# Order and places of the last modulation items in a streamed decoder block

**Trace summary.** The page is one execution under the profiler, slowest core; times in us unless marked ns, Lnnn a source line. Parts: engine busy times, 40 slices in busy tenths (PEclk is TensorE's granted clock), DMA queues, the critical chain, the costliest instruction groups (busy, mean ns, idle before and its releaser), DMA issues.

```text
span 349.5 us, 4617 instructions; the slowest of 8 cores (346.7 to 349.5 us)
## 1 busy us (share of the span) xinstructions
PE 321.3 (92%) x1899; PEld 191.4 (55%) x1899; DVE 154.8 (44%) x273; ACT 91.3 (26%) x176; POOL 12.1 (3%) x13
## 2 busy tenths in 40 slices
PE   5969999999999999989999899999997999995756
PEld 0437787776667933474359679984336533321212
DVE  4344647774998663369544366133133111100002
ACT  2551324323365732352330511111301100000000
POOL 0100000200000030005000000000000000000000
PEclk9996999999999999999999998999998799999998
DMA  7999999999999999999999699999999999999993
GB/s 191 316 321 346 344 339 348 283 360 319 327 348 343 339 348 339 341 350 330 339 324 317 220 309 345 334 349 332 342 353 349 337 354 313 313 342 347 336 292 134
DMA packets 17225, 112.81 MB, mean 323 GB/s; under 512 B 2183, under 2 KB 2823, under 8 KB 4276
## 3 DMA queue, kind: packets, MB, share of 16 engines
q1 hardware_dynamic: 16992, 112.20, 95.8%
q10 hardware_dynamic: 212, 0.32, 0.4%
HBM read 112.18 MB, written 0.33 MB: 322 GB/s over the span
## 4 chain that ended last, share of the span: by engine, by line
PE 72%; DMA 23%; ACT 2%; DVE 1%; issue 1%; SPq 1%; ACTq 0%; DVEq 0%
DMA wraw<-in_stream 23%; PE ps L1387 17%; PE ps L1337 11%; PE ps L1338 10%; PE ps L1339 10%; PE ps L1439 3%; PE ps L1323 2%; PE ps L1299 2%; PE ps L1575 2%; PE ps L1450 1%; PE ps L1409 1%; PE ps L1647 1%; PE ps L1533 1%; PE ps L1420 1%; PE ps L1605 1%
## 5 line engine op out<-in xcount | busy, mean ns | idle before, releaser
L1337 PE MATMUL ps<-uhi,wparts 128*128 128x512 f32 (+1 forms) x96 | 36.8, 384 | 3.1 <-DVE ulo L945 3.1
L974 DVE COPY ybuf<-ps 128x512 f32<-128x512 f32 x13 | 9.0, 692 | 66.8 <-PE ps L1387 65.3
L1387 PE MATMUL ps<-wraw,ust 128*64 128x512 f32 x160 | 37.0, 596 | 0.0
L1338 PE MATMUL ps<-ulo,wparts 128*128 128x512 f32 (+1 forms) x96 | 34.7, 362 | 0.0
L1339 PE MATMUL ps<-uhi,wparts 128*128 128x512 f32 (+1 forms) x96 | 34.7, 361 | 0.0
L1387 PE MATMUL ps<-wraw,hdn 128*64 128x512 f32 x112 | 27.0, 615 | 8.2 <-DMA wraw<-in_stream 8.2
L1387 PE MATMUL ps<-wraw,u 128*64 128x512 f32 x128 | 30.4, 612 | 2.7 <-DMA wraw<-in_stream 2.7
L896 DVE TENSOR_TENSOR wparts<-wraw,wparts 128x512 fp32r<-128x512 f32 x40 | 28.2, 732 | 6.3 <-ACT wparts L670 6.1
L670 ACT CAST wparts<-wraw 128x512 fp32r<-128x512 f32 x40 | 23.2, 618 | 24.3 <-DMA wraw<-in_stream 12.3
L1337 PEld LDWEIGHTS ps<-uhi,wparts 128*128 128x128 f32 x96 | 18.4, 192 | 14.6 <-issue 11.4
L1387 PEld LDWEIGHTS ps<-wraw,ust 128*64 128x64 f32 x160 | 11.5, 136 | 19.9 <-issue 19.9
(11 more groups left out here) (291 smaller groups left out, 505.8 us busy)
## 6 DMA issues: line engine op xcount, KB each, us to landing
wraw<-in_stream SPq DMA_DIRECT2D x101, 1024.0 KB, 19.8
xT<-in_xT SPq DMA_DIRECT2D x4, 512.0 KB, 8.0
wraw<-in_stream SPq DMA_DIRECT2D x4, 512.0 KB, 32.3
wraw<-in_stream SPq DMA_DIRECT2D x1, 768.0 KB, 26.8
stage<-toeplitz_rows SPq DMA_DIRECT2D x4, 96.0 KB, 21.0
wraw<-in_stream SPq DMA_DIRECT2D x1, 256.0 KB, 24.7
out_own<-obuf SPq DMA_DIRECT2D x2, 128.0 KB, 1.8
cst<-in_cst SPq DMA_DIRECT2D x1, 230.0 KB, 3.9
```

The costliest lines, as they stand in the source:

```text
L974: V.tensor_copy(ybuf[:, e % 2, :], ps[:, BANKS[b], :]).then_inc(y_copied, 1)
L1337: T.matmul(o, ah, bh, start=start, stop=False)
L1338: T.matmul(o, ah, bl, start=False, stop=False)
L1387: last = T.matmul(ps[side * OWN:(side + 1) * OWN, BANKS[b], :], st[:, row if k0 is None else k0 + k, :], wraw[q][:, c0:c0 + PN], start=row ...
```

**Old kernel.**

| what | before |
|---|---|
| time, median of 3 runs | 351.08 us (350.82 to 352.15) |
| the profiled execution | 351.18 us, span 349.5 us |
| PE busy | 321.3 us (92%) |
| DVE busy | 154.8 us (44%) |
| ACT busy | 91.3 us (26%) |
| HBM read | 112.18 MB, 322 GB/s over the span |
| chain that ended last | PE 72%, DMA 23%, ACT 2%, DVE 1% |
| PE idle before the hdn products (L1387), on the stream | 8.2 us |
| PE idle before the ust products (L1387) | 0.0 us |

**Computes.**

```python
ada = silu(c) @ w_ada + b_ada                     # w_ada 1024 x 6144
shift1, scale1, gate1, shift2, scale2, gate2 = split(ada, 6)
u = rms_norm(x) * (1 + scale1) + shift1
aq, ak, av, mq, mk, mv, mo, mi, mf, gates = split(u @ w_in)
y_att = dilated_attention(aq, ak, av) @ w_att_out # 3 groups of 4 heads
h = mlstm(mq, mk, mv, mi, mf)                     # 8 heads
y_ml = (rms_norm(h) * sigmoid(mo)) @ w_ml_out
g_att, g_ml = split(sigmoid(gates), 2)            # "ga", "gb"
x = x + gate1 * ((g_att * y_att + g_ml * y_ml) @ w_out)
u2 = rms_norm(x) * (1 + scale2) + shift2
out = x + gate2 * (square(relu(u2 @ w_ff1)) @ w_ff2)
```

**Patch.** Five modulation items now stand in a row ahead of the items mv0 and mv1 (before: two there, three behind item at). LATE gets one place more, at 191.125 KB, from the event "heads" (the scores are done) to block ml; four tiles move out of that memory, and ScalarE waits for it to be given back ahead of gate b. The ranks at which items and places come free get fractions. VectorE does one of the three moved sums ahead of its first g copies and two right behind them.

```diff
--- before.py
+++ after.py
@@ -121,7 +121,7 @@
 AM = 32
 STREAM = []
 for _item in ("""a mkq a a a mkq a a mkq a a mkq a a k0 a a a a k0 a a k1 v1 k1 v1 qa qa qa qa a qb qb qb qb v2 v2 mo mo mo mo
-a a ga ga ga ga gb v0 v0 gb a a mv0 mv0 mv1 mv1 gb at a a a """ + " ".join(ORDER[nth("at", 1):])).split():
+a a ga ga ga ga gb v0 v0 gb a a a a a mv0 mv0 mv1 mv1 gb at """ + " ".join(ORDER[nth("at", 1):])).split():
     _kind = "a" if _item == "a" else "w"
     STREAM.append((_kind, sum(k == _kind for k, _ in STREAM)))
 POS = {s: n for n, s in enumerate(STREAM)}
@@ -133,22 +133,27 @@
 STAGES = 15
 
 
+LATE_SUMS = [nth("qa", 2), nth("mo", 0) - 0.7, nth("mo", 0) - 0.4] + [nth("gb", 0) - f for f in (0.7, 0.5, 0.3)] + [
+    nth("v0", 0) - 0.6, nth("v0", 0) - 0.4]
+
+
 def ada_panel(a):
 
     if a < NF:
         return max(a - 2, 0) // 2
     if a < NB:
         return END["mkq"] + 1 + max(a - NF - 2, 0) // PK
-    return nth("qb", 1) if a == NB else nth("mo", 0) if a < NB + 3 else nth("gb", 0) if a < NB + 5 else nth("mv0", 0)
+    return LATE_SUMS[a - NB]
 
 
 LATE = [(152.125, 0, "sums", END["k0"]),
         (120, END["k0"], "conv", nth("v2", 0)),
         (128.0625, nth("qa", 2), "silu", nth("mo", -1)),
-        (80, -1, "free", nth("gb", 0)), (191.125, -1, "early", nth("qb", 0)), (160.125, nth("gb", 0), "mscores", nth("gb", 3)),
+        (80, -1, "free", nth("gb", 0)), (191.125, -1, "early", nth("qb", 0)), (160.125, nth("v0", 0) - 0.2, "mscores", nth("gb", 3)),
+        (191.125, nth("mo", 0) - 0.5, "heads", nth("ml", 0)),
         (56, END["v1"], "v1", NP + 2), (64, END["v1"], "v1", NP + 2), (72, END["v1"], "v1", NP + 2),
-        (144.125, nth("mo", 0), "scores", nth("gb", 1)), (152.125, nth("qb", 2), "k0_norm", nth("gb", 1)),
-        (128.0625, END["ga"], "g0", NP + 2), (80, END["v0"], "v0", NP + 2),
+        (144.125, nth("mo", 0) - 0.5, "scores", nth("gb", 1)), (152.125, nth("qb", 2), "k0_norm", nth("gb", 1)),
+        (128.0625, nth("gb", 0) - 0.1, "g0", NP + 2), (80, END["v0"], "v0", NP + 2),
         (96, nth("mv0", 0), "g2", NP + 2), (104, nth("mv0", 0), "g2", NP + 2), (112, nth("mv0", 0), "g2", NP + 2),
         (144.125, nth("mv0", 0), "nq", NP + 2), (152.125, nth("mv0", 0), "nq", NP + 2),
         (88, END["mv1"], "mv1", NP + 2), (120, END["mv1"], "mv1", NP + 2), (136.125, END["ml"], "ada", NP + 2)]
@@ -311,10 +316,10 @@
     relu = at("relu", 189.125, [P, DC, OWN])
     qs = at("qs", 191.125, [P, 2 * AH, OWN])
     qn = at("qn", 193.125, [P, NG + 1, AH, OWN])
-    pT1 = at("pT1", 193.125, [P, 2, P])
-    pT2 = at("pT2", 194.125, [OWN, 2, P])
-    sqj = at("sqj", 193.125, [P, MLH // 2, DV])
-    sigA = at("sigA", 195.125, [P, DC, OWN])
+    pT1 = at("pT1", 174.125, [P, 2, P])
+    pT2 = at("pT2", 175.125, [OWN, 2, P])
+    sqj = at("sqj", 172.125, [P, MLH // 2, DV])
+    sigA = at("sigA", 187.125, [P, DC, OWN])
     scaled = at("scaled", 195.125, [P, DC, OWN])
     qf = at("qf", 197.125, [P, 2 * AH, OWN])
     sigB = at("sigB", 197.125, [P, DC, OWN])
@@ -590,7 +595,7 @@
                         block_done(sp, "v1")
                     elif event == "k0_norm":
                         sp.wait_ge(k0_normed, AH)
-                    elif event == "scores":
+                    elif event in ("scores", "heads"):
                         sp.wait_ge(scores_done, 1)
                     elif event == "g0":
                         sp.wait_ge(g_done, 4)
@@ -857,6 +862,7 @@
 
             norm(0)
             norm(1)
+            taken_back(act, "heads")
             gate("gb", sigB)
             A.preload_act_table_set("natural_log_exp_and_others")
 
@@ -1159,8 +1165,8 @@
             V.tensor_copy(pT1[:], ps[:, 3, 0:256].rearrange("p (a q) -> p a q", q=P))
             V.tensor_copy(pT2[:], ps[0:OWN, 3, 256:512].rearrange("p (a q) -> p a q", q=P)).then_inc(pT_ready, 1)
             copy_block("ga")
-            late_sum(NB + 3)
-            late_sum(NB + 4)
+            for a in range(NB + 3, NB + 6):
+                late_sum(a)
 
             def g_copy(n):
 
@@ -1173,6 +1179,8 @@
                     V.tensor_copy(st, bank).then_inc(g_dve, 1)
 
             g_copy(0)
+            for a in range(NB + 6, NA):
+                late_sum(a)
             for j in range(TT):
                 dve.wait_ge(mscores_done, j + 1)
                 dve.wait_ge(z_exp, j + 1)
@@ -1182,8 +1190,6 @@
             for j in range(TT):
                 dve.wait_ge(w_rounded, j + 1)
                 V.tensor_tensor(W_lo[:, j], Z[:, j], W_hi[:, j].bitcast(F32), ALU.subtract).then_inc(mweights_ready, 1)
-            for a in range(NB + 5, NA):
-                late_sum(a)
             g_copy(1)
             g_copy(2)
```

**After the run.** The edit saved 0.73% of the run time.

The kernel after took 348.51 us (median of 6 runs, 347.81 to 349.59) against 351.0 us before (6 runs): a ratio of 0.9927, 95% interval 0.9907 to 0.9946, or about 2.5 us less. The profiled execution took 347.81 us with a span of 346.1 us.

The account below looks back on a forecast made before the run. The prediction took the stream of 1 MB weight items as the bound. It expected about 2.8 us of the 3.5 us lost at 190 to 200 us back: 351.1 - 2.8 = 348.3 us, range 345.8 to 351.3 us.

Parts of the forecast that it names:

- A microsecond of transfer lost earlier is a microsecond at the end: Whole kernel: the weight stream bounds it, so transfer time lost earlier returns at the end, as long as TensorE keeps up.
- The size, 2.8 us against 2.5: Stream gap from 190 to 200 us: most of the lost transfer time was expected back, about 2.8 us.
- The 3.5 us: Transfer time lost from 190 to 200 us, where the share is 0.65 against 1.00 in the ten microseconds before.
- Every place is taken, and SyncE waits for one: From 190 to 200 us: TensorE's products use up no item, all places are full, and SyncE waits for a place.
- One more place is worth about 3 us: Memory of the heads' tiles, 8 KB, from the scores to gate b: a further place gives about 3 us of stream.
- places come free inside the gap: Last three modulation items, six places earlier: VectorE uses each up in 2.35 us near 190 us, not from 206 us.
- A part of the gap may come back: From 210 to 227 us: no modulation item is left to free a place, so some loss may return; no size given.
- The sums fit: VectorE, 193.1 to 198.1 us: two sums (4.7 us) go into 4.33 us idle, with up to 0.5 us delay.
- The numerator items, placed later: Stream order: these items land three places, some 9 us, later, still well ahead of their use after 227 us.
- TensorE's clock as the cause: Rival in the experiments: the gain came with TensorE's granted clock, 0.94 before and 0.98 after, not the stream; no chance given.

**Why the prediction was right in its total, and wrong in its parts.**

**The main cause.** The weight stream used to run dry at 190 to 196 us. In the kernel after it does not, and it does not run dry at 223 to 229 us instead. From 170 to 240 us the eight cores read at a mean of 324.6 GB/s before and 337.5 after: 12.9 GB/s over 70 us are 0.90 MB, which at the stream's 341 GB/s (the mean from 240 to 300 us, in both) are 2.6 us. The time fell by 2.5 us. Behind each dry spell is a hold: SyncE, which issues in order, waits at one item for memory that TensorE's products give back, to about 193 us the first time and to about 227 us the second. The change puts more items ahead of both. Two changes of one number each show the cause. In the kernel before, SyncE is held first at gb.2, the third item of gate b. With mv1.1 held in its stead, one item sooner, the rate was 312.8 GB/s and the time 2.7 us longer. In the kernel after, with only ou.0 and ou.1 (the first items of w_out) exchanging their places, so that one item fewer goes ahead of the second hold, the rate was 327.0 GB/s and the ratio to before 1.0000 (0.9976 to 1.0024): the gain of the slowest core was gone, and 0.5 us were left in the mean span of the cores.

**"A microsecond of transfer lost earlier is a microsecond at the end": right.** 1 GB/s over these 70 us is 0.2 us of stream. Of the six changed kernels with a time, the outermost follow this: minus 11.8 GB/s went with plus 2.7 us, plus 12.9 with minus 2.5. The four in between, from minus 0.6 to plus 4.8 GB/s, were within 0.6 us of the kernel before, which is within the noise of the slowest core. The mean span of all cores shows the slope there too: minus 0.6, plus 1.5, plus 2.4 and plus 4.8 GB/s went with 0.2, 0.3, 0.5 and 0.7 us less, where the slope gives 0.1 us more and 0.3, 0.5 and 1.0 less.

**The size, 2.8 us against 2.5: right, by a rough road.** The 3.5 us came from the DMA share of core 1 alone, which had the largest gap. Over eight cores the rate is the better measure.

**"Every place is taken, and SyncE waits for one": wrong, and this step failed.** SyncE was held for 16.6 us, to 193.1 us, at gb.2, while the places of ga.3 and a20, free at 181.5 and 187.0 us, stood empty behind it. The plan had ranked the place of event g0 as free with block ga, which is about 12 us before it really is. With that one rank moved and nothing else, the gap at 190 to 196 us closed (344.5 GB/s against 265.6). So at this gap the limit was which place each item was given, and not how many there were.

**"One more place is worth about 3 us" and "places come free inside the gap": wrong as separate terms.** The further place alone gave a ratio of 0.9990 and the new order alone 1.0009. The place closed the first gap (330.0 GB/s) but opened the second (298.8): ou.0 was still held to 227 us, and SyncE stood there 17.8 us instead of 11.5. The order alone left the first gap (232.8). The terms don't add up: neither alone keeps both stretches whole. What counts is that the stream is an item further at both holds. Order and place together did that in the trace (336.7 GB/s), without the finer ranks; no time stands beside that rate.

**"A part of the gap may come back" from 210 to 227 us: right as a mechanism, too small as told.** In the kernel after only a dip remains. But in the three variants with a time that closed the first gap alone (one rank moved, the place alone, the kernel after with ou.0 held) later gaps took back all or most of the gain, to ratios of 0.9983, 0.9990 and 1.0000.

**"The sums fit": right.** On core 1 the five sums were done by 197.8 us and the score weights started at 197.7 us, against 198.1 before. The numerator items, placed later, made TensorE wait for nothing: on the slowest core its waits for the stream lie in the feed-forward part, none before a numerator product.

**TensorE's clock as the cause: no.** In the profiled runs the mean clock was 0.939 to 0.990 by core before and 0.975 to 0.994 after. But over the timed runs cores gained at either clock. Those below 0.95 took 346.08 us after (13 core spans), against 347.99 (101) and 347.31 (60) in two sets of runs of the kernel before, on two chips; those at 0.965 or more took 345.38 (34), against 347.37 (61) and 347.03 (38). That is 1.2 to 1.9 us less at the low clock and 1.7 to 2.0 at the high one. The low clock itself cost a core 0.3 to 0.7 us in each of these sets. No spans of the kernel before are known from beside the kernel after.

**What to carry to other kernels.**

When one queue issues in order into places that are planned ahead, a gap in it is first a question of which item it is held at, and then of how many places there are: list the long waits of the issuing engine and what stood free behind them. Before a gap is counted as a gain, go on to the next hold. A stream that arrives there earlier waits longer, and the gain stays only if one more item is issued ahead of that hold too. And one measured rate over a stretch that covers all the holds ranks variants better than any single gap does. In these runs the mean span of the cores followed that rate where the time of the slowest core no longer told the variants apart.

**What the runs showed of the hardware.**

A gap of one core is partly its neighbour's gain. In the kernel after with the places of ou.0 and ou.1 exchanged, core 1 got 38 GB/s at 226 to 229 us while core 0 got 374 at a DMA share of 0.95, more than the 341 of the steady stretches:

```profile
223.00:226.00 3.00, 3.00 (x18) 1.86 (x17) 1.05 (x2) 0.00 (x0) 0.00 (x0) 1.00 0.66 235
226.00:229.00 3.00, 3.00 (x50) 2.65 (x50) 0.68 (x1) 0.00 (x0) 0.00 (x0) 1.00 0.95 374
```

In the same 3 us cores 2 and 3 had 412 and 273 GB/s, cores 4 and 5 415 and 262, cores 7 and 6 396 and 298. That the cores of such a pair share a source was not tested on its own. The Trainium skill, page "HBM Reference", section "Specifications (TRN2)", says that the two cores of a memory domain share its bandwidth, about 358 GB/s each when both stream, while one alone reaches more. The rows agree: 341 GB/s is the steady rate, and in windows of 3 us from 187 to 235 us, in the seven profiles that go with a time, a core reached 400 GB/s or more only where some core had less than 300 in that window or in the one before it.

After a gap the stream ran slower for a time at a full DMA share. From 196 to 208 us the kernel before had a share of 1.00 at 308.5 GB/s, the kernel after the same share at 340.4 (means of eight cores). Of the 0.90 MB that the kernel before lost, 0.38 MB lie in these 12 us and 0.49 MB in the gap of 6 us itself. The variants repeat it: with the gap, the kernel with the new order alone had 312.1 GB/s in these 12 us and the one with mv1.1 held 302.4; without it, the one with the further place alone had 335.6 and the one with ou.0 and ou.1 exchanged 341.1. Why was not found. Whoever reads only the share misses this part.

At a low clock TensorE is almost the limit too. In the profile of the kernel before, cores 2 to 7 had a mean granted clock of 0.80 to 0.82 from 260 to 345 us. Core 2:

```profile
260.00:345.00 85.00, 80.23 (x348) 31.22 (x344) 12.48 (x24) 4.92 (x10) 0.00 (x0) 0.81 0.95 321
```

From 280 us on every 5 us of this core show 0.81. It waited for the stream only 2.0 us in all after 200 us, where cores 0 and 1, at mean clocks of 0.990 and 0.971 over the span, waited 13.8 and 11.0 us. What sets the low clock off was not found: TensorE was busy without a break from 200 to 228 us on cores 0, 1 and 2 alike. Presumably much more stream than was won here would not come through on such cores; that was not tried.
